# First weight blocks and x of an encoder layer loaded in smaller transfers, and two tiles of x converted earlier

## The chip, the cores and the metric

The kernel runs on all 8 cores of one Trainium2 chip, each core with its own 128 of the 1024 tokens. The metric is the device time of the slowest core in microseconds (us); the kernel before takes 336.73 us (median of 3 runs, 336.53 to 337.09). In the texts PE is the matmul engine (TensorE), ACT is ScalarE, DVE is VectorE and SP is the engine that issues nearly all transfers (SyncE).

## The reference

One encoder layer on x (1, 1024, 1024), float32. Only its first part is touched by the change: the input projection, the short gated convolution that reads three of its column groups, and the values of the differential attention.

```python
proj = x @ w_in[l]
qa, ka, va, qb, kb, vb, cb, cc, cu = jnp.split(proj, SPLIT_POINTS, axis=-1)
y_a = window_sink_attention(qa, ka, va, sink[l])
y_b = differential_attention(qb, kb, vb, lam, subln_g[l], lambda_init)
y_c = short_gated_conv(cb, cc, cu, conv_w[l])        # cb * conv3(cc * cu)
gates = jax.nn.sigmoid(x @ w_gate[l] + b_gate[l])
merged = (gates_0 * (y_a @ w_branch[l, 0]) + gates_1 * (y_b @ w_branch[l, 1])
          + gates_2 * (y_c @ w_branch[l, 2]))
x = layer_norm(ALPHA * x + merged @ w_out[l], ln1_g[l], ln1_b[l])
x = layer_norm(ALPHA * x + (silu(gate) * up) @ w_ffn_down[l], ln2_g[l], ln2_b[l])
```

## The kernel before

All weights come as blocks of 128 partitions by 2048 float32 (1 MiB), in the order in which they are used. SP loads them one after the other into a ring of six buffers, `raw[0]` to `raw[5]` (further buffers join late in the program); `load_block` (lines 802 to 814) first waits, on the semaphore `block_used`, until PE has used the block that was in the buffer. SP carries out its issues in order, so whatever stands behind a wait is issued after it.

Blocks 0 to 5 belong to the convolution: two blocks each of the projections cc, cu and cb, called conv 0 to conv 5 here. PE multiplies them in plain float32 with `xc`, the core's own 128 tokens and two tokens ahead of them: 16 matmuls a block (2 column groups of 128, 8 rows of 128 called kt), and each matmul shows as two records in the trace. Blocks 0 and 1 are loaded in pieces by `load_piece` (lines 830 to 832), which cover kt 0-1, 2-3, 4-7 of block 0 and kt 0-3, 4-7 of block 1 (`FIRST_KTS`), and PE goes through them row by row, waiting for each piece (lines 1460 to 1469). For blocks 2 to 5 PE waits for the whole block.

Block 6 is V: the first half of the values of the differential attention, for all 1024 tokens. From here on, products are made of three matmuls with split operands: ACT writes the high part (`w_hi`, line 912, `x_hi`, line 917), DVE subtracts it from the original for the low part (`w_lo`, line 1161, `x_lo`, line 1167), and PE multiplies high by high, high by low and low by high (lines 1404 to 1406). V's block is split in four parts, and x in tiles of 128 tokens, numbered 0 to 7. Tile 0 comes out of `xc`; tiles 1 to 7 are loaded by `load_x`: tile 1 alone, then 2 and 3, 4 and 5, 6 and 7 in one transfer each. PE makes one token tile j of V after the other (24 matmuls each, step `("v", 0, j)`) and waits for `x_lo` of tile j; before tile j it also waits until ACT has copied the sums of tile j-2 out (line 941). After tile 7 comes the first gate block (its first matmul is line 1659).

The order of the work on PE, ACT and DVE is one list of steps, written out in `Script.write`; each engine carries out those steps that are its own, in this order. The part that the change touches:

```python
for w, name in enumerate(("cc", "cu", "cb")):
    for part in range(2):
        take((name, part), split=False)
        if w == 2 and part:
            splits(1)
            do(("x", 0))
        do(("conv", w, part))
        leave((name, part))
take(("v", 0))
values(0, 0, 1)
do(("x", 1))
values(0, 1, 2)
```

`splits(1)` is the splitting of V's block, `("x", p)` the splitting of the p-th transfer of x, and `("conv", 2, 1)` on DVE and ACT is the gating of the last convolution result (lines 1196 and 932).

Of the kernel before, what the change touches and what calls it, by code (L numbers as in the profile page):

```python
# [24 lines left out]
PART = 128  # L25
# [20 lines left out]
X_PIECES = 4  # L46
FIRST_KTS = [(0, 2, 4, 8), (0, 4, 8)]
XC_KTS = (0, 8)
# [43 lines left out]
class Script:  # L92
# [20 lines left out]
    def do(self, *steps):  # L113
        self.steps += steps
# [34 lines left out]
    def write(self):  # L149
# [30 lines left out]
# [3 lines that stand above are left out]
                if w == 2 and part:  # L183

                    splits(1)
                    do(("x", 0))
                do(("conv", w, part))
                leave((name, part))

        take(("v", 0))  # L190
        values(0, 0, 1)
        do(("x", 1))
        values(0, 1, 2)
        do(("x", 2))
        values(0, 2, 4)
        do(("x", 3), ("picks",))
        for j in range(4, KT):
# [195 lines left out]


def ring_places():

    queue = [(n, None) for n in range(RING)]
    left = iter(SCRIPT.left)
    places, before, turns = [], [], []
    for b in range(len(BLOCKS)):  # L400
        queue[0:0] = [(n, None) for n in RING_GROWS.get(b, ())]
        if not queue:

            name = next(left)
            queue.append((places[AT[name]], name))
        n, last = queue.pop(0)
        turns.append(places.count(n) + 1)
        places.append(n)
        before.append(last)
    return places, before, turns  # L410
# [5 lines left out]
def build_program(nc):  # L416
# [14 lines left out]
    with ctx:  # L431
# [153 lines left out]
        raw_landed = [sem(f"raw_landed{n}") for n in range(RING + EARLY + MORE + LATE)]  # L585
        piece_landed = [[sem(f"piece{b}_{n}_landed") for n in range(len(kts) - 1)] for b, kts in enumerate(FIRST_KTS)]
        x_landed = [sem(f"x_landed{n}") for n in range(X_PIECES)]
        xc_landed = [sem(f"xc_landed{n}") for n in range(len(XC_KTS) - 1)]
# [114 lines left out]
        def slot(b):  # L703
            return RING_PLACE[b]

        def landed(b):

            return 16 * (RING_TURN[b] - (slot(b) < len(FIRST_KTS)))

# [91 lines left out]
        def _(sp):  # L801
# [14 lines left out]
            def load_x(p):  # L816
                first = 1 if p == 0 else 0
                sp.dma_start(x_raw[:, 2 * p + first:2 * p + 2, :, :], x_all[p][:, first:2]).then_inc(x_landed[p], 16)

# [10 lines left out]
            def load_piece(b, n):  # L830
                cols = slice(2 * PART * FIRST_KTS[b][n], 2 * PART * FIRST_KTS[b][n + 1])
                sp.dma_start(raw[b][:, cols], weights[b][:, cols]).then_inc(piece_landed[b][n], 16)

            load_x_conv(0)
            for n in range(len(FIRST_KTS[0]) - 1):
                load_piece(0, n)
            for n in range(len(FIRST_KTS[1]) - 1):
                load_piece(1, n)
            for b in range(len(BLOCKS)):
                if b >= len(FIRST_KTS):  # L840
                    load_block(b)
                if b == AT["cu", 0]:

                    sp.wait_ge(bias_cleared, 1)
                    for row in (0, LOW_ROWS):
                        sp.dma_start(bias_raw[row:row + len(UNITS), :], gate_bias).then_inc(bias_landed, 16)
                if b == AT["cu", 0]:
                    sp.dma_start(taps_in[:, :, :], taps).then_inc(taps_landed, 16)
                elif b == AT["v", 0]:
                    load_x(0)  # L850
                    load_x(1)
                    load_x(2)
                elif b == AT["v", 0] + 1:
                    load_x(3)
                elif b == AT["v", 0] + 2:
# [38 lines left out]
        def _(act):  # L894
            for step in SCRIPT.steps:
                k, a = step[0], step[1:]
                if k == "hi":
                    s, = a
                    b = SPLITS[s]
                    act.wait_ge(raw_landed[slot(b)], landed(b))  # L900
                    hi = w_hi[SCRIPT.hi_buffer[s]]
# [6 lines left out]
                    elif s >= SPLIT_BUFFERS + MORE:  # L908

                        act.wait_ge(b_scored, B_HEADS)  # L910
                    for cols in split_parts(s):
                        act.activation(hi[:, cols], raw[slot(b)][:, cols], ACT.Copy).then_inc(split_hi, 1)  # L912
                elif k == "x":
                    p, = a
                    act.wait_ge(x_landed[p], 16)
                    for t in (2 * p, 2 * p + 1) if p else (1,):
                        act.activation(x_hi[:, t, :, :], x_raw[:, t, :, :], ACT.Copy).then_inc(x_hi_made, 1)
# [188 lines left out]
        def _(dve):  # L1106
# [46 lines left out]
            for step in SCRIPT.steps:  # L1153
# [9 lines left out]
                elif k == "x":  # L1163
                    p, = a
                    for t in (2 * p, 2 * p + 1) if p else (1,):
                        dve.wait_ge(x_hi_made, t + 1)
# [234 lines left out]
        def _(pe):  # L1401
# [49 lines left out]
            for step in SCRIPT.steps:  # L1451
                k, a = step[0], step[1:]
                if k == "conv":
# [5 lines left out]
                    products = [(c, kt) for c in range(2) for kt in range(KT)]  # L1459
                    if b < len(FIRST_KTS):  # L1460

                        products.sort(key=lambda product: product[1])
                    else:
                        pe.wait_ge(raw_landed[slot(b)], landed(b))
                    for c, kt in products:
                        if b == c == 0 and kt in XC_KTS:
                            pe.wait_ge(xc_landed[XC_KTS.index(kt)], 16)
                        if b < len(FIRST_KTS) and c == 0 and kt in FIRST_KTS[b]:
                            pe.wait_ge(piece_landed[b][FIRST_KTS[b].index(kt)], 16)
# [384 lines left out]
```

## Time and profile before

| what | value |
| --- | --- |
| time, median of 3 runs | 336.73 us |
| the profiled execution, its own time | 336.86 us |
| its span, slowest core (core 3) | 335.1 us |
| spans of the 8 cores | 333.3 to 335.1 us |
| PE busy | 323.1 us (96%) |
| DVE busy, ACT busy | 235.0 us, 207.1 us |
| loaded from HBM | 80.26 MB, 241 GB/s over the span |
| PE clock granted | 0.997 of full on core 3 |

The span runs from a core's first instruction to its last; the time has 336.86 - 335.1 = 1.76 us around the span of the slowest core. A timeline row gives the start, the duration from the first to the last instruction of the row, engine, line, operation, output and input, and in brackets how long the engine had been idle and what ended that. The duration of a transfer is counted from its issue by SP to its landing.

### The profile page before, as it was taken

Reading aid. Unit: us, or ns where it says so; the run is one execution under the profiler, and the core shown is the slowest. Engines: PE = TensorE matmul, PEld = TensorE weight load, DVE = VectorE, ACT = ScalarE, POOL = GpSimd, SP = SyncE. Lnnn points to the kernel's source line nnn. Section 1 sums busy time; section 2 is a strip of 40 time slices with the busy share of each in tenths; the row PEclk is TensorE's granted clock in tenths of the full one; section 3 lists DMA queues with packets and bytes.
Section 4 is the critical chain, followed back from the end, with each engine's and each line's share of the span. In section 5 each row is a group of like instructions: output and inputs, shape, how many; then the busy total and the mean of one; then the engine's idle time right before and its main releaser. Section 6 shows DMA issues by size and latency. Waiting matters only on the chain.

```text
span 335.1 us, 4698 instructions; the slowest of 8 cores (333.3 to 335.1 us)
## 1 busy us (share of the span) xinstructions
PE 323.1 (96%) x1850; PEld 278.7 (83%) x1850; DVE 235.0 (70%) x321; ACT 207.1 (62%) x301; POOL 3.1 (1%) x14
## 2 busy tenths in 40 slices
PE   8699999999999999999999999999999999999992
PEld 4699999878988888888899998887888888888872
DVE  1026858689864247768872855898899998887784
ACT  2004668767658126686774768957799777776530
POOL 3000000000000000000000000000000000000000
PEclk9999999999999999999999999999999999999998
DMA  7999995999940030333555999999999999999201
GB/s 187 289 334 381 315 348 183 327 308 338 347 164 0 2 114 11 127 125 119 200 199 189 239 346 320 320 333 327 342 336 339 344 339 340 334 339 315 93 0 65
DMA packets 12432, 81.09 MB, mean 242 GB/s; under 512 B 1517, under 2 KB 1518, under 8 KB 3322
## 3 DMA queue, kind: packets, MB, share of 16 engines
q1 hardware_dynamic: 12410, 80.79, 72.4%
q8 instruction: 15, 0.25, 0.3%
q14 instruction: 7, 0.06, 0.1%
HBM read 80.26 MB, written 0.52 MB: 241 GB/s over the span
## 4 chain that ended last, share of the span: by engine, by line
PE 74%; DMA 14%; DVE 6%; ACT 4%; issue 2%; SPq 0%; ACTq 0%; DVEq 0%
PE pair L1404 21%; PE pair L1406 21%; PE pair L1405 20%; DMA raw<-weights 14%; PE pair L1444 3%; DVE w_lo L1161 3%; ACT w_hi L912 3%; PE pair L1630 2%; PE pair L1608 1%; PE pair L1605 1%; PE pair L1567 1%; PE pair L1471 1%; PE pair L1418 1%; PE pair L1423 1%; PE pair L1419 1%
## 5 line engine op out<-in xcount | busy, mean ns | idle before, releaser
L1161 DVE TENSOR_TENSOR w_lo<-raw,w_hi 128x1024 fp32r<-128x1024 f32 (+1 forms) x116 | 133.4, 1202 | 29.5 <-ACT w_hi L912 29.3
L912 ACT ACTIVATE w_hi<-raw 128x1024 fp32r<-128x1024 f32 (+1 forms) x116 | 114.1, 1039 | 16.3 <-DMA raw<-weights 11.4
L1405 PE MATMUL pair<-w_lo,x_hi 128*128 128x512 f32 (+1 forms) x272 | 92.3, 339 | 0.0
L1404 PE MATMUL pair<-w_hi,x_hi 128*128 128x256 f32 (+1 forms) x252 | 85.3, 338 | 0.2 <-DVE x_lo L1167 0.2
L1406 PE MATMUL pair<-w_hi,x_lo 128*128 128x256 f32 (+1 forms) x252 | 84.6, 336 | 0.0
L1405 PEld LDWEIGHTS pair<-w_lo,x_hi 128*128 128x128 f32 x272 | 51.6, 190 | 5.6
L1404 PEld LDWEIGHTS pair<-w_hi,x_hi 128*128 128x128 f32 x252 | 47.8, 190 | 5.0 <-issue 0.4
L1406 PEld LDWEIGHTS pair<-w_hi,x_lo 128*128 128x128 f32 x252 | 47.8, 190 | 4.9
L1404 PE MATMUL pair<-x_hi,w_hi 128*128 128x512 f32 (+1 forms) x80 | 29.9, 374 | 0.0
L1406 PE MATMUL pair<-x_hi,w_lo 128*128 128x512 f32 (+1 forms) x80 | 29.5, 369 | 0.0
L1405 PE MATMUL pair<-x_lo,w_hi 128*128 128x512 f32 (+1 forms) x80 | 29.4, 368 | 0.0
L1471 PE MATMUL pair<-xc,raw 128*128 128x130 f32 (+1 forms) x192 | 22.5, 277 | 2.6 <-DMA raw<-weights 2.6
L1471 PEld LDWEIGHTS pair<-xc,raw 128*128 128x128 f32 x192 | 21.9, 191 | 3.3 <-DMA raw<-weights 3.0
L1283 DVE TENSOR_TENSOR keys<-pair,keys 64x512 fp32r<-64x512 f32 x16 | 11.0, 688 | 17.3 <-ACT keys L1011 17.0
L1404 PE MATMUL pair<-w_hi,h_hi 128*128 128x512 f32 (+1 forms) x48 | 18.9, 393 | 0.7 <-DVE h_lo L1386 0.7
L1011 ACT ACTIVATE keys<-pair 64x512 fp32r<-64x512 f32 x16 | 9.5, 592 | 15.4 <-PE pair L1406 15.2
L1406 PE MATMUL pair<-w_hi,h_lo 128*128 128x512 f32 (+1 forms) x48 | 18.0, 374 | 0.0
L1405 PE MATMUL pair<-w_lo,h_hi 128*128 128x512 f32 (+1 forms) x48 | 17.9, 373 | 0.0
L1404 PEld LDWEIGHTS pair<-x_hi,w_hi 128*128 128x128 f32 x80 | 15.1, 189 | 2.6 <-issue 0.2
L1406 PEld LDWEIGHTS pair<-x_hi,w_lo 128*128 128x128 f32 x80 | 15.1, 188 | 2.6
L1405 PEld LDWEIGHTS pair<-x_lo,w_hi 128*128 128x128 f32 x80 | 15.1, 189 | 2.4
L941 ACT ACTIVATE values<-pair 128x256 f32<-128x256 f32 x16 | 6.1, 383 | 17.2 <-PE pair L1406 17.2
(207 smaller groups left out, 421.5 us busy)
## 6 DMA issues: line engine op xcount, KB each, us to landing
raw<-weights SPq DMA_DIRECT2D x68, 1024.0 KB, 14.7
x_raw<-x_all SPq DMA_DIRECT2D x3, 1024.0 KB, 24.1
norm_in<-norms SPq DMA_DIRECT2D x4, 512.0 KB, 16.5
raw<-weights SPq DMA_DIRECT2D x3, 512.0 KB, 11.1
xc<-x_conv SPq DMA_DIRECT2D x1, 520.0 KB, 4.6
raw<-weights SPq DMA_DIRECT2D x2, 256.0 KB, 5.6
x_raw<-x_all SPq DMA_DIRECT2D x1, 512.0 KB, 18.8
x_res<-x_own SPq DMA_DIRECT2D x1, 512.0 KB, 9.0
```

What stands on the lines that cost most here:

```text
L912: act.activation(hi[:, cols], raw[slot(b)][:, cols], ACT.Copy).then_inc(split_hi, 1)
L941: act.activation(values[:, j, cols], value_sums(part, j), ACT.Copy).then_inc(v_copied, 1)
L1011: act.activation(keys[h % 2][m][rows, halves(half)], pair[0][rows, halves(half)], ACT.Copy)\
L1161: dve.tensor_tensor(w_lo[slot(b)][:, cols], raw[slot(b)][:, cols], f32(hi[:, cols]), ALU.subtract)\
L1283: dve.tensor_tensor(keys[h % 2][m][map_rows(1 - m), halves(half)], pair[0][rows, halves(half)], f32(keys[h % 2][m][rows, halves(half)]), A ...
L1404: pe.matmul(sums, stat_hi, mov_hi, start=first, stop=False)
L1405: pe.matmul(sums, stat_hi, mov_lo, start=False, stop=False)
L1406: return pe.matmul(sums, stat_lo, mov_hi, start=False, stop=last)
L1418: pe.matmul(pair[1][:, halves(0)], x1_hi[:, kt, :], w_high[:, mov], start=kt == 0, stop=False)
L1444: ins = pe.transpose(sums[:, PART * n:PART * n + PART], tile, ident[:, :])
L1471: ins = pe.matmul(conv_sums(w, s, c, n_tok), raw[slot(b)][:, col:col + PART], xc[:, kt, tokens], start=kt == 0, stop=kt == KT - 1)
L1630: ins = pe.matmul(pair[1][:, HALF:HALF + PART], weights_t[:, j, :], values[:, j, PART * h:PART * h + PART], start=j == 0, stop=j == KT - 1)
```

## The change

The blocks of the convolution and V are loaded in more pieces: blocks 0 and 1 in four quarters each (kt 0-1, 2-3, 4-5, 6-7), blocks 2 to 5 and V in two halves each. PE waits for each piece in its first column group; ACT waits for V's two halves apart. x is loaded as tiles 1, 2 and 3 each by itself, then 4 and 5, then 6 and 7, in the same order of bytes as before. In the list of steps, the splitting of tile 2 moves ahead of the last convolution step, and that of tile 3 takes the place that tiles 2 and 3 had.

```diff
-FIRST_KTS = [(0, 2, 4, 8), (0, 4, 8)]
+FIRST_KTS = [(0, 2, 4, 6, 8)] * 2 + [(0, 4, 8)] * 4
+X_TILES = ((1,), (2,), (3,), (4, 5), (6, 7))
+BY_ROWS = 2
...
-                    do(("x", 0))
+                    do(("x", 0), ("x", 1))
                 do(("conv", w, part))
...
         values(0, 0, 1)
-        do(("x", 1))
+        do(("x", 2))
         values(0, 1, 2)
-        do(("x", 2))
+        do(("x", 3))
         values(0, 2, 4)
-        do(("x", 3), ("picks",))
+        do(("x", 4), ("picks",))
...
+IN_PIECES = {**dict(enumerate(FIRST_KTS)), AT["v", 0]: (0, 4, 8)}
...
             for b in range(len(BLOCKS)):
-                if b >= len(FIRST_KTS):
+                if b not in IN_PIECES:
                     load_block(b)
+                elif b:
+                    if RING_BEFORE[b] is not None:
+                        sp.wait_ge(block_used, used(RING_BEFORE[b]))
+                    for n in range(len(IN_PIECES[b]) - 1):
+                        load_piece(b, n)
...
                     for cols in split_parts(s):
+                        if b in IN_PIECES and cols.start // (2 * PART) in IN_PIECES[b]:
+                            act.wait_ge(piece_landed[b][IN_PIECES[b].index(cols.start // (2 * PART))], 16)
                         act.activation(hi[:, cols], raw[slot(b)][:, cols], ACT.Copy).then_inc(split_hi, 1)
...
-                    if b < len(FIRST_KTS):
+                    if b < BY_ROWS:
 
                         products.sort(key=lambda product: product[1])
-                    else:
-                        pe.wait_ge(raw_landed[slot(b)], landed(b))
                     for c, kt in products:
...
-                        if b < len(FIRST_KTS) and c == 0 and kt in FIRST_KTS[b]:
+                        if c == 0 and kt in FIRST_KTS[b]:
                             pe.wait_ge(piece_landed[b][FIRST_KTS[b].index(kt)], 16)
```

SP's queue at the start, before. `raw_50` to `raw_55` are the ring's six buffers; `raw_50` comes twice, for block 0 and for V.

```order
L828 DMA xc<-x_conv 128x1040
L832 DMA raw_50<-weights 128x512 x2
L832 DMA raw_50<-weights 128x1024
L832 DMA raw_51<-weights 128x1024 x2
L814 DMA raw_52<-weights 128x2048
...
L814 DMA raw_55<-weights 128x2048
L814 DMA raw_50<-weights 128x2048 [waits block_used]
L818 DMA x_raw<-x_all 128x1024
L818 DMA x_raw<-x_all 128x2048 x2
```

And the same queue now:

```order
L833 DMA xc<-x_conv 128x1040
L837 DMA raw_50<-weights 128x512 x4
L837 DMA raw_51<-weights 128x512 x4
L837 DMA raw_52<-weights 128x1024 x2
...
L837 DMA raw_55<-weights 128x1024 x2
L837 DMA raw_50<-weights 128x1024 [waits block_used]
L837 DMA raw_50<-weights 128x1024
L823 DMA x_raw<-x_all 128x1024 x3
L823 DMA x_raw<-x_all 128x2048
```

The order of the bytes is the same; there are seven more issues ahead of V's first half and eight ahead of tile 1.

ACT's queue from V's splitting on, before (`x_hi` rows are tile 1, then tiles 2 and 3):

```order
L912 ACTIVATE w_hi_62<-raw_50 128x512 [waits raw_landed0]
L912 ACTIVATE w_hi_62<-raw_50 128x512 x3
L917 ACTIVATE x_hi<-x_raw 128x1024 [waits x_landed0]
L932 ACTIVATE yc_hi<-conv 128x256 [waits conv_gated]
L941 ACTIVATE values<-pair 128x256 [waits v_summed]
L917 ACTIVATE x_hi<-x_raw 128x1024 [waits x_landed1]
L917 ACTIVATE x_hi<-x_raw 128x1024
```

And now:

```order
L924 ACTIVATE w_hi_62<-raw_50 128x512 [waits piece6_0_landed]
L924 ACTIVATE w_hi_62<-raw_50 128x512
L924 ACTIVATE w_hi_62<-raw_50 128x512 [waits piece6_1_landed]
L924 ACTIVATE w_hi_62<-raw_50 128x512
L929 ACTIVATE x_hi<-x_raw 128x1024 [waits x_landed0]
L929 ACTIVATE x_hi<-x_raw 128x1024 [waits x_landed1]
L944 ACTIVATE yc_hi<-conv 128x256 [waits conv_gated]
L953 ACTIVATE values<-pair 128x256 [waits v_summed]
L929 ACTIVATE x_hi<-x_raw 128x1024 [waits x_landed2]
```

Tile 2 now stands ahead of `yc_hi` and of the copy of the first values; on DVE its `x_lo` stands ahead of the last gating in the same way.

## Rows read from the trace of the kernel before

**Rows 1.** Spans and granted clock of cores 3 and 5.

```profile
core 3: 335.1 us, clock 0.997
core 5: 334.4 us, clock 0.998
```

**Rows 2.** PE's timeline on core 3, convolution.

```profile
7.16 1.95 PE L1471 MATMUL pair<-xc,raw 128*128 128x130 f32 x16
10.32 2.06 PE L1471 MATMUL pair<-xc,raw 128*128 128x130 f32 x16 [1.22 <-DMA raw<-weights]
13.77 18.47 PE L1471 MATMUL pair<-xc,raw 128*128 128x130 f32 x160 [1.39 <-DMA raw<-weights]
```

**Rows 3.** The same on core 4 (first row) and core 5 (second row), last wait.

```profile
20.81 10.99 PE L1471 MATMUL pair<-xc,raw 128*128 128x130 f32 x96 [1.29 <-DMA raw<-weights]
17.87 14.99 PE L1471 MATMUL pair<-xc,raw 128*128 128x130 f32 x128 [1.60 <-DMA raw<-weights]
```

**Rows 4.** PE's timeline on core 3: V's tiles 0 and 2, first gate block.

```profile
32.00 0.36 PE L1404 MATMUL pair<-w_hi,x_hi 128*128 128x256 f32 x1
...
38.17 0.36 PE L1404 MATMUL pair<-w_hi,x_hi 128*128 128x256 f32 x1 [0.18 <-DVE x_lo L1167]
...
55.52 0.40 PE L1659 MATMUL pair<-bias_rows,picks 128*128 128x512 f32 x1
```

**Rows 5.** ACT's timeline on core 3, from V's splitting on.

```profile
30.36 2.20 ACT L912 ACTIVATE w_hi<-raw 128x512 fp32r<-128x512 f32 x4 [0.78 <-DMA raw<-weights]
32.46 1.04 ACT L917 ACTIVATE x_hi<-x_raw 128x1024 fp32r<-128x1024 f32 x1
...
35.45 0.37 ACT L941 ACTIVATE values<-pair 128x256 f32<-128x256 f32 x1
35.72 2.00 ACT L917 ACTIVATE x_hi<-x_raw 128x1024 fp32r<-128x1024 f32 x2
```

**Rows 6.** DVE's timeline on core 3: tile 1, last gating, tiles 2 and 3.

```profile
33.54 1.23 DVE L1167 TENSOR_TENSOR x_lo<-x_raw,x_hi 128x1024 fp32r<-128x1024 f32 x1
34.68 0.42 DVE L1196 TENSOR_TENSOR conv<-pair,conv 128x256 f32<-128x256 f32 x1
...
36.80 2.36 DVE L1167 TENSOR_TENSOR x_lo<-x_raw,x_hi 128x1024 fp32r<-128x1024 f32 x2 [0.79 <-ACT x_hi L917]
```

**Rows 7.** Tile 1 of x on core 3: SP's issue, and from issue to landing.

```profile
12.78 0.59 SPq L818 DMA_DIRECT2D x_raw<-x_all  x1
x_raw<-x_all SPq DMA_DIRECT2D x1, 512.0 KB, 18.8
```

**Rows 8.** The same on core 5.

```profile
13.09 0.64 SPq L818 DMA_DIRECT2D x_raw<-x_all  x1
x_raw<-x_all SPq DMA_DIRECT2D x1, 512.0 KB, 19.6
```

**Rows 9.** Tiles 2 and 3 of x on core 3, from issue (13.4) to landing.

```profile
x_raw<-x_all SPq DMA_DIRECT2D x1, 1024.0 KB, 20.7
```

**Rows 10.** Transfers in four stretches: core 3 at 20:26, 28.5:30, 6:10; core 0 at 7.5:8.

```profile
DMA packets 273, 2.01 MB, mean 335 GB/s; under 512 B 29, under 2 KB 29, under 8 KB 29
DMA packets 141, 0.64 MB, mean 426 GB/s; under 512 B 19, under 2 KB 19, under 8 KB 107
DMA packets 300, 0.96 MB, mean 240 GB/s; under 512 B 37, under 2 KB 37, under 8 KB 300
DMA packets 91, 0.19 MB, mean 377 GB/s; under 512 B 13, under 2 KB 13, under 8 KB 91
```

**Rows 11.** Busy time by engine at 180:190, core 3; last columns: DMA share, GB/s.

```profile
180.00:190.00 10.00, 10.00 (x74) 9.48 (x73) 5.53 (x5) 6.34 (x8) 0.00 (x0) 1.00 0.80 211
```

**Rows 12.** All of PE's own waits on core 3 from 60 us on.

```profile
PE pair L1444 <- DVE x L1142: 0.8, 2, 0.5
PE pair L1404 <- DVE h_lo L1386: 0.7, 1, 0.7
```

**Rows 13.** ACT's timeline near the end, core 3.

```profile
310.96 2.01 ACT L912 ACTIVATE w_hi<-raw 128x1024 fp32r<-128x1024 f32 x2 [1.95 <-DMA raw<-weights]
```

More of the change, by code:

```diff
@@ L585, in build_program @@
         raw_landed = [sem(f"raw_landed{n}") for n in range(RING + EARLY + MORE + LATE)]
-        piece_landed = [[sem(f"piece{b}_{n}_landed") for n in range(len(kts) - 1)] for b, kts in enumerate(FIRST_KTS)]
-        x_landed = [sem(f"x_landed{n}") for n in range(X_PIECES)]
+        piece_landed = {b: [sem(f"piece{b}_{n}_landed") for n in range(len(kts) - 1)] for b, kts in IN_PIECES.items()}
+        x_landed = [sem(f"x_landed{n}") for n in range(len(X_TILES))]
         xc_landed = [sem(f"xc_landed{n}") for n in range(len(XC_KTS) - 1)]
@@ L706, in landed @@
         def landed(b):
-            return 16 * (RING_TURN[b] - (slot(b) < len(FIRST_KTS)))
+            return 16 * sum(slot(n) == slot(b) and n not in IN_PIECES for n in range(b + 1))
         def used(name):
@@ L816, in load_x @@
             def load_x(p):
-                first = 1 if p == 0 else 0
-                sp.dma_start(x_raw[:, 2 * p + first:2 * p + 2, :, :], x_all[p][:, first:2]).then_inc(x_landed[p], 16)
+                t, n = X_TILES[p][0], len(X_TILES[p])
+                sp.dma_start(x_raw[:, t:t + n, :, :], x_all[t // 2][:, t % 2:t % 2 + n]).then_inc(x_landed[p], 16)
             def load_norm(n):
@@ L830, in load_piece @@
             def load_piece(b, n):
-                cols = slice(2 * PART * FIRST_KTS[b][n], 2 * PART * FIRST_KTS[b][n + 1])
-                sp.dma_start(raw[b][:, cols], weights[b][:, cols]).then_inc(piece_landed[b][n], 16)
+                cols = slice(2 * PART * IN_PIECES[b][n], 2 * PART * IN_PIECES[b][n + 1])
+                sp.dma_start(raw[slot(b)][:, cols], weights[b][:, cols]).then_inc(piece_landed[b][n], 16)
             load_x_conv(0)
@@ L836, in _ @@
                 load_piece(0, n)
-            for n in range(len(FIRST_KTS[1]) - 1):
-                load_piece(1, n)
             for b in range(len(BLOCKS)):
-                if b >= len(FIRST_KTS):
+                if b not in IN_PIECES:
                     load_block(b)
+                elif b:
[3 more added lines that the diff above has]
+                        load_piece(b, n)
                 if b == AT["cu", 0]:
@@ L852, in _ @@
                     load_x(2)
+                    load_x(3)
                 elif b == AT["v", 0] + 1:
-                    load_x(3)
+                    load_x(4)
                 elif b == AT["v", 0] + 2:
@@ L899, in _ @@
                     b = SPLITS[s]
-                    act.wait_ge(raw_landed[slot(b)], landed(b))
+                    if b not in IN_PIECES:
+                        act.wait_ge(raw_landed[slot(b)], landed(b))
                     hi = w_hi[SCRIPT.hi_buffer[s]]
@@ L915, in _ @@
                     act.wait_ge(x_landed[p], 16)
-                    for t in (2 * p, 2 * p + 1) if p else (1,):
+                    for t in X_TILES[p]:
                         act.activation(x_hi[:, t, :, :], x_raw[:, t, :, :], ACT.Copy).then_inc(x_hi_made, 1)
@@ L1164, in _ @@
                     p, = a
-                    for t in (2 * p, 2 * p + 1) if p else (1,):
+                    for t in X_TILES[p]:
                         dve.wait_ge(x_hi_made, t + 1)
```

## The prediction

> **What bounds the kernel now.** I read the spans of the cores first. Core 3 is the slowest at 335.1 us and core 5 next with 334.4 [rows 1]; the metric is the slowest core, so both have to be followed. Then the waits of PE. From 60 us to the end PE waits 1.5 us in all [rows 12], so the kernel is bound by PE from there on, and a shift of PE's work at 55.52 us, where the first gate block begins [rows 4], should arrive at the end nearly whole. What is left is the start, read in PE's timeline: PE stands still 1.22 us before block 0's last piece and 1.39 us before block 1's first [rows 2], then runs through 160 records in 18.47 us, 0.1139 us a record if the overlap at the end is left out (32.00 - 13.77 = 18.23 us [rows 2, 4]). Two records are a matmul, 0.228 us; a block of 16 takes 3.65 us. Other cores have their last wait later: core 4 before block 3, 1.29 us, and core 5 before block 2, 1.60 us [rows 3]. V's tiles take (55.52 - 38.17) / 6 = 2.89 us each [rows 4], and tile 2 waits for `x_lo`: 38.17 is 6.17 us after tile 0 began, where two tiles need 5.78, so 0.39 us are lost around tile 2, of which the trace names 0.18.
>
> **The change, part by part.** *Blocks 0 to 5 in smaller pieces.* A piece lands when its last byte does, whatever is behind it, so the last quarter or half of a block comes when the larger piece came before; what changes is how much PE still has to do then. On core 3 the first half of block 1 started PE at 13.77, with 8 matmuls on it. Now quarter 0 has come earlier, and at 13.77 only quarter 1's 4 matmuls of that half are open: 4 x 0.228 = 0.91 us less work behind the same landing. On core 4 and 5 the last wait was for a whole block; now 4 matmuls of its first column group run on the first half, and the gain is the same 0.91 us, as long as the first half is there that much earlier (0.52 MB at 335 GB/s [rows 10] are 1.56 us, enough). So PE reaches V at 31.09 on core 3, and on core 5 at 32.61 - 0.91 = 31.70 (its convolution ends at 17.87 + 14.99 = 32.86 [rows 3], and on core 3 V began 0.24 us before the modelled end, 13.77 + 18.47 against 32.00 [rows 2, 4]).
>
> *V in halves.* V's block landed at 30.36, where ACT's idle time ended [rows 5]. PE needs its first of four parts, which takes ACT 0.65 and DVE about 0.68 us: 31.7. Without the halves this would eat most of the 0.91. The first half lands 1.2 to 1.6 us before the second (0.52 MB at 426 or 335 GB/s [rows 10]), 29.1 at the latest, so the first part is ready at 30.4, before PE comes at 31.09; the third part is ready at 31.7, and PE needs it at 31.09 + 1.45 = 32.5. This costs nothing and is a cover for the first term.
>
> *Tile 1.* It lands at 12.78 + 18.8 = 31.6 [rows 7]. Before, ACT took it up at 32.46, because V's four parts had begun only at 30.36 [rows 5]. Now the parts are done at 31.5, and ACT takes it at 31.6. ACT and DVE took 33.54 + 1.23 - 32.46 = 2.31 us for it [rows 5, 6], and PE started 0.14 us after `x_lo` in the case of tile 2 (36.80 + 1.23 = 38.03 to 38.17 [rows 4, 6]). PE can begin tile 1 at 31.6 + 2.45 = 34.05; from V's start it would be 31.09 + 2.89 = 33.98. So tile 1's landing is what ends the gain: 0.07 us of a wait on core 3.
>
> *Tile 2 ahead.* Tiles 2 and 3 landed at 13.4 + 20.7 = 34.1 [rows 9]; tile 2 by itself should come halfway from 31.6, at 32.85. ACT is free of tile 1 at 32.65, so `x_hi` is done at 33.9, `x_lo` at 35.2, and PE needs it at 34.05 + 2.89 = 36.94. The wait at 38.17 goes, and PE gains 38.17 - 36.94 = 1.23 us by then. What is late next is the copy of tile 0's sums, which PE needs for tile 2: behind `x_lo` stand the gating (0.42 [rows 6]), `yc_hi` (0.42) and the copy (0.37 [rows 5]), with hand-overs some 1.3 us, so 36.5. It has 0.4 us to spare. Tile 3 follows on ACT at 36.5 and is ready at 38.8, one us before its use at 39.8. The later tiles are less pressed, since their transfers stand where they stood.
>
> *More issues and completions.* SP has seven more issues ahead of V, at most 0.6 us each by tile 1's row, so 4.2 us. Even if V's issue moved by all of that, its transfer would still be queued behind others, as tile 1's 18.8 us from issue to landing show [rows 7]. The cover is that backlog of four to five blocks; if it were gone, each us of issue would be one of landing. The completions of eight more transfers ahead of tile 1 cost little: 29 packets of under 512 B (a transfer's completions) pass in 6 us that move 335 GB/s [rows 10]. I take nothing for them, bounded by 0.3 us.
>
> *Do smaller pieces flow as fast?* The rows of a half block are 4 KB, of a quarter 2 KB, against 8 KB in a whole block. This is the unknown, bounded from both sides. A stretch with only 8 KB rows moves 335 GB/s; one where tile 1's 4 KB rows are the larger part moves 426; quarters alone on core 0 move 377; the slowest stretch, core 3 with the first two blocks in flight, moves 240 [rows 10]. The five halved blocks ahead of tile 1 are 5.24 MB: 15.6 us at 335, 21.8 at 240, 12.3 at 426. So tile 1 could land 6 us later or 3 us earlier. I take no change: both neighbours in size are at least as fast, and core 0's 377 falls in the same microseconds in which core 3 is slow, so that stretch is slow by something else than size.
>
> The Trainium skill speaks against this part (DMA: Bandwidth & Descriptors, section Bandwidth): batch transfers to 1 MiB or more for 75% of peak. By the page's fit of 2.0 us and the bytes at 436 GB/s, a half block by itself would move 164 GB/s, and the sum would be a loss of more than 10 us (an estimate). The trace's overlapping transfers do not agree: 377 GB/s with quarters [rows 10].
>
> **The sum.** Core 3: V's end moves from 55.52 to 34.05 + 7 x 2.89 = 54.28, by 1.24 us. Core 5: tile 1 lands at 13.09 + 19.6 = 32.7 [rows 8], PE begins it at 35.15 instead of 35.50 (32.61 + 2.89); with its tile 2 wait gone some 0.4 us in all, 334.4 to 334.0. Core 3 comes to 335.1 - 1.2 = 333.9. The slowest is then at 334.0, 1.1 us under 335.1. Later transfers wait for buffers that PE frees: the DMA share is 0.80 at 180 to 190 us [rows 11], so the last long stream too starts earlier when PE does. Against the profiled execution of 336.86 the sum is 335.76; that execution lies 0.13 above the median, so I say **335.7 us**.
>
> **The rivals.** *The gain ends at tile 1.* If x lands some tenths later than I take it, or the slowest core is one whose tile 1 is as late as core 5's plus core 3's slow end, PE gives back at tile 1 what it won: 0.3 to 0.5 us remain, 336.4. For it: the margin at tile 1 is nil on both cores. Against it: core 3 has won by tile 2 anyway.
>
> *The end is bound by transfers.* On core 3 ACT waits 1.95 us for a weight block at 311 [rows 13], and PE loses 0.7 us to it [rows 12]. If that stream did not start earlier, core 3 would keep its end: 336.8. Against it stands the share of 0.80 just before [rows 11].
>
> *Smaller pieces flow slower, the other side.* At 290 GB/s, halfway between 240 and 335, 5.24 MB take 18.1 us, 2.5 more. Tile 1 lands at 34.1, PE begins it at 36.55 and tile 2 at 39.44, against 38.17 before: 1.3 us slower, 338.1. It decides from 1.3 us of delay, that is below 310 GB/s. For it: 240 GB/s in the one stretch with the first pieces in flight. Against it: 377 and 426. The skill's rule above is this rival at its extreme.
>
> *More than forecast.* If the halves flow at 400 GB/s as the stretch with 4 KB rows, PE is held only by the start, 335.2.
>
> **How the numbers follow.** A measurement of this kernel can tell about 0.2% (0.7 us) from no change. Forecast (335.4 to 336.05) 0.50; more than forecast 0.12; the gain ends at tile 1, 0.20; the end bound by transfers 0.07; slower pieces 0.11, nearly all of it above 337.4. Faster: 0.50 + 0.12 = 0.62. Same: 0.27. Slower: 0.11. The range takes in all but the last case and the fringe of the best: 335.1 to 336.8.
>
> **What would show it.** On PE: waits of under 1 us in quarters in blocks 0 and 1, V's start near 31.1 on core 3, no wait before tile 2, the first gate block near 54.3. On ACT: `w_hi` of V begun near 29, in two pairs, and tile 1 taken up as it lands at 31.6. On DVE: tile 2's `x_lo` straight after tile 1's. The forecast is wrong if tile 1 lands after 32.5, if a stretch of 20 to 26 us moves clearly under 335 GB/s, or if PE's waits after 60 us grow over 1.5 us.

## The result, and the profile after

The change makes the kernel slower: 341.35 us (median of 8 runs) against 336.75 us before (median of 8), ratio 1.0123 with a 95% interval of 1.0106 to 1.014, about 4.1 us. Two of the eight executions took 357 us in a slower state of the chip, in which the kernel before can fall too; the ratio, here and below, leaves such executions out. The profiled execution took 340.14 us. Of its cores, these four are read below:

```profile
core 2: 338.2 us, clock 0.998
core 3: 334.7 us, clock 0.996
core 4: 336.8 us, clock 0.988
core 5: 336.6 us, clock 0.997
```

Core 3, the slowest before, is now the fastest. Core 2 is the slowest. Its PE timeline, rows with a wait, V's first matmul and the first gate block (columns as in [rows 2, 4]):

```profile
9.57 4.74 PE L1481 MATMUL pair<-xc,raw 128*128 128x130 f32 x40 [0.29 <-DMA raw<-weights]
15.45 1.16 PE L1481 MATMUL pair<-xc,raw 128*128 128x130 f32 x8 [1.14 <-DMA raw<-weights]
17.56 14.94 PE L1481 MATMUL pair<-xc,raw 128*128 128x130 f32 x128 [0.95 <-DMA raw<-weights]
32.26 0.36 PE L1416 MATMUL pair<-w_hi,x_hi 128*128 128x256 f32 x1
...
34.38 0.39 PE L1416 MATMUL pair<-w_hi,x_hi 128*128 128x256 f32 x1 [0.44 <-DVE w_lo L1173]
...
38.04 0.39 PE L1416 MATMUL pair<-w_hi,x_hi 128*128 128x256 f32 x1 [1.97 <-DVE x_lo L1179]
...
42.31 0.39 PE L1416 MATMUL pair<-w_hi,x_hi 128*128 128x256 f32 x1 [1.14 <-ACT values L953]
...
59.68 0.40 PE L1669 MATMUL pair<-bias_rows,picks 128*128 128x512 f32 x1
```

The first gate block begins at 59.68; before, no core was later than 55.84 with it. Behind it nothing differs: from there to the end of the span are 278.5 us (before 278.5 to 279.6 on the eight cores), and PE's waits from 60 us on are one row, half of [rows 12]:

```profile
PE pair L1456 <- DVE x L1154: 0.8, 2, 0.5
```

So the whole loss lies in the first 60 us. Core 2 reaches the first gate block 4.5 us later than before (59.68 against 55.17). The same core before:

```profile
15.99 14.79 PE L1471 MATMUL pair<-xc,raw 128*128 128x130 f32 x128 [0.21 <-DMA raw<-weights]
30.58 0.39 PE L1404 MATMUL pair<-w_hi,x_hi 128*128 128x256 f32 x1
...
34.22 0.39 PE L1404 MATMUL pair<-w_hi,x_hi 128*128 128x256 f32 x1 [0.51 <-DVE x_lo L1167]
37.83 0.36 PE L1404 MATMUL pair<-w_hi,x_hi 128*128 128x256 f32 x1 [0.47 <-ACT values L941]
```

So 1.7 us are lost ahead of V (32.26 against 30.58): the 128 records of blocks 2 to 5 begin at 17.56 instead of 15.99, because the first half of block 2 comes later than the whole block came before. Most of the rest is lost in V's tiles: 0.44 us for `w_lo`, 1.97 instead of 0.51 ahead of tile 1, 1.14 instead of 0.47 ahead of tile 2. ACT on core 2 shows what the tiles wait for (compare [rows 5]):

```profile
29.75 1.14 ACT L924 ACTIVATE w_hi<-raw 128x512 fp32r<-128x512 f32 x2
32.97 1.15 ACT L924 ACTIVATE w_hi<-raw 128x512 fp32r<-128x512 f32 x2 [2.08 <-DMA raw<-weights]
35.68 1.06 ACT L929 ACTIVATE x_hi<-x_raw 128x1024 fp32r<-128x1024 f32 x1 [1.55 <-DMA x_raw<-x_all]
38.88 1.06 ACT L929 ACTIVATE x_hi<-x_raw 128x1024 fp32r<-128x1024 f32 x1 [2.15 <-DMA x_raw<-x_all]
41.57 0.42 ACT L944 ACTIVATE yc_hi<-conv 128x256 fp32r<-128x256 f32 x1 [1.63 <-DVE conv L1208]
41.89 0.36 ACT L953 ACTIVATE values<-pair 128x256 f32<-128x256 f32 x1
```

Each of V's second half, tile 1 and tile 2 ends an idle time of ACT of 1.55 to 2.15 us, and the releaser is a transfer. PE's wait at 42.31 is the same thing at one remove: the copy of tile 0's sums (41.89) stands in ACT's order behind the late tile 2. The transfers, core 2 at 26 to 34 us:

```profile
DMA packets 556, 2.05 MB, mean 256 GB/s; under 512 B 58, under 2 KB 58, under 8 KB 554
```

Nearly all its packets are under 8 KB, and the 16 engines are busy 99% of these 8 us. They move 256 GB/s; before, seven of the eight cores moved 351 to 380 in the same stretch (core 2: 288).

Core 4 loses time in a second way. Its last wait in the convolution, and the stretches of 2 us around it (columns as in [rows 11], clock third from the end):

```profile
17.41 16.38 PE L1481 MATMUL pair<-xc,raw 128*128 128x130 f32 x128 [1.93 <-DMA raw<-weights]
```

```profile
16.00:18.00 2.00, 0.59 (x5) 0.59 (x6) 0.00 (x0) 0.00 (x0) 0.00 (x0) 1.00 1.00 311
18.00:20.00 2.00, 2.00 (x12) 1.77 (x11) 0.00 (x0) 0.00 (x0) 0.00 (x0) 0.56 1.00 390
20.00:22.00 2.00, 2.00 (x12) 2.00 (x12) 0.00 (x0) 0.00 (x0) 0.00 (x0) 0.58 1.06 406
22.00:24.00 2.00, 2.00 (x20) 2.00 (x19) 0.86 (x4) 0.00 (x0) 0.00 (x0) 1.00 1.05 260
```

After PE had stood 1.93 us, the granted clock was 0.56 and 0.58 for 4 us, close to the lower of the two levels. The same 128 records take 16.38 us there and 14.94 on core 2, so that costs some 1.4 us. Core 7 shows nearly the same (0.74 and 0.50 after a wait of 2.41 us). Core 3 had a wait of 1.36 us and no such drop.

### The profile page after: what moved, and what is told of

Read it like the earlier page. It is cut to its first block, busy times and chain, and to the rows that moved or that the text cites. A ratio compares the mean times of both kernels' runs of the same rounds, so it can differ in the third digit from the quotient of the medians.

```text
span 338.2 us, 4707 instructions; the slowest of 8 cores (334.7 to 338.2 us)
## 1 busy us (share of the span) xinstructions
PE 323.7 (96%) x1850; PEld 279.1 (83%) x1850; DVE 235.2 (70%) x321; ACT 206.6 (61%) x301; POOL 3.1 (1%) x14
## 4 chain that ended last, share of the span: by engine, by line
PE 82%; DMA 7%; SPq 4%; ACT 3%; DVE 2%; issue 1%; ACTq 0%; DVEq 0%
PE pair L1416 24%; PE pair L1418 23%; PE pair L1417 23%; DMA x_raw<-x_all 7%; PE pair L1456 3%; SPq L837 3%; PE pair L1640 2%; ACT w_hi L924 2%; PE pair L1615 1%; PE pair L1618 1%; PE pair L1577 1%; PE pair L1430 1%; PE pair L1435 1%; PE pair L1431 1%; DVE y L1154 0%
## 5 line engine op out<-in xcount | busy, mean ns | idle before, releaser
L1173 DVE TENSOR_TENSOR w_lo<-raw,w_hi 128x1024 fp32r<-128x1024 f32 (+1 forms) x116 | 133.4, 1202 | 30.9 <-ACT w_hi L924 30.6
L1481 PEld LDWEIGHTS pair<-xc,raw 128*128 128x128 f32 x192 | 21.9, 191 | 3.4 <-DMA raw<-weights 3.2
L1029 ACT ACTIVATE prob<-prob,low 128x1024 f32<-128x1024 f32 x8 | 9.2, 1151 | 12.0 <-DVE low L1311 12.0
## 6 DMA issues: line engine op xcount, KB each, us to landing
x_raw<-x_all SPq DMA_DIRECT2D x3, 512.0 KB, 21.9
```

Of the source, the lines that this page charges most:

```text
L1029: act.activation(prob[h % 2][m][:, :], prob[h % 2][m][:, :], ACT.Exp, scale=-1.0, bias=low[:, h, m:m + 1], accum_out=den[:, h, m:m + 1]).t ...
L1173: dve.tensor_tensor(w_lo[slot(b)][:, cols], raw[slot(b)][:, cols], f32(hi[:, cols]), ALU.subtract)\
L1481: ins = pe.matmul(conv_sums(w, s, c, n_tok), raw[slot(b)][:, col:col + PART], xc[:, kt, tokens], start=kt == 0, stop=kt == KT - 1)
```

## The experiments

The theory to begin with: smaller pieces flow slower, so everything behind them comes late. Its rivals: the moved steps of x do the harm, or only the quarters do. Ratios are to the kernel before, run beside each on the same chip, with the 95% interval.

| run | what it is | ratio |
| --- | --- | --- |
| e1 | before + the x steps and single tiles | 1.000 [0.9979, 1.002] |
| e2 | before + blocks 0, 1 in quarters | 1.006 [1.004, 1.0081] |
| e3 | before + blocks 2 to 5 in halves | 1.0054 [1.0033, 1.0075] |
| e4 | before + V in halves | 1.0075 [1.0047, 1.0103] |
| e5 | change, weight pieces contiguous | 1.0046 [1.0024, 1.0068] |
| e6 | before, blocks 2 to 5 as 2 x 64 partitions | 1.0211 [1.0174, 1.0247] |
| e7 | before, blocks 2 to 5 in rows of 4 KB, one transfer | 1.0037 [1.0018, 1.0055] |
| e8 | before, two pieces fewer | 1.0004 [0.9993, 1.0015] |
| e9 | change, weights and x contiguous | 0.9969 [0.995, 0.9987] |
| e10 | e1 contiguous | 0.9964 [0.9947, 0.9982] |
| e11 | e10 with two pieces fewer | 0.9972 [0.9949, 0.9994] |
| e12 | change, blocks 2 to 5 in quarters too | 1.0217 [1.0183, 1.0252] |
| e13 | before, whole blocks with 8 KB gaps | 1.0011 [0.9995, 1.0028] |
| e14 | before, contiguous | 0.9982 [0.9971, 0.9993] |
| e15 | e12 contiguous | 1.0001 [0.9987, 1.0015] |
| e16 | e14 + blocks 2 to 5 in halves | 0.9991 [0.9978, 1.0003] |
| e17 | change, rows 10 KB apart | 0.9976 [0.9957, 0.9994] |
| e18 | change, rows 16 KB apart | 1.0167 [1.0133, 1.02] |

"Contiguous" means that the bytes of one piece, or of one tile of x, lie one behind the other in memory. In the kernel and in the change a block is stored partition by partition, 8 KB each, so that a half reads 128 rows of 4 KB, and a quarter 128 rows of 2 KB, that start 8 KB apart; a single tile of x is the same, 4 KB in 8.

**Parts of the change, e1 to e4.** Each is the kernel before with one table (or, for e1, the tiles and steps of x) as in the change; below in the order e1, e2, e3, e4.

```diff
+X_TILES = ((1,), (2,), (3,), (4, 5), (6, 7))
...
+FIRST_KTS = [(0, 2, 4, 6, 8)] * 2 + [(0, 8)] * 4
...
+FIRST_KTS = [(0, 2, 4, 8), (0, 4, 8)] + [(0, 4, 8)] * 4
...
+IN_PIECES = {**dict(enumerate(FIRST_KTS)), AT["v", 0]: (0, 4, 8)}
```

In the texts of these four runs the letters stand for the theories that they state; from e5 on, C is the one of gaps.

> The kernel before with only the x part of the change: tiles 1, 2 and 3 of x in transfers of their own, tile 2 split ahead of the last gating. Theory A (the halved blocks make the queue slower and x lands late; the steps of x are harmless): as fast as before or up to 0.2% faster, 336.1 to 336.8 us, tile 2's wait of about 0.4 us gone, first gate block near 55.1 on the slowest core. Theory B (the order of the steps does the harm, ACT waits for tile 2 and the copy of V's sums comes late): slower by 2 to 4 us, with PE waiting for ACT's copy before tile 2.

> The kernel before with only blocks 0 and 1 in quarters. Theory A (halved blocks 2 to 5 and V are the cause): within 0.2% of before, 336.2 to 337.2 us. Theory C (the 2 KB rows of the quarters are the cause, since they come first and delay all that follows): slower by 2 to 4 us, V's first tile and tile 1 of x later by as much.

> The kernel before with only blocks 2 to 5 in halves. Theory A: slower by 2 to 4 us, 338.5 to 340.5 us; the stretch from 18 to 31 us moves under 310 GB/s where before moved 340 to 370, and tile 1 of x lands 2 to 4 us later. Theory C: as before, 336.2 to 337.2.

> The kernel before with only V's block in halves. Theory A by share (one halved block of five): 0.3 to 1 us slower or hidden, 336.6 to 337.6, with tile 1 of x landing about 0.5 us later. If the harm needed only the V block, it would be slower by 2 us or more.

Each kind of splitting costs by itself, V's alone 0.75%, so neither theory A nor theory C holds alone. The three add up to 1.9%, more than the change's 1.2%, so their costs overlap. The moved steps of x cost nothing in the median (e1), but they are not harmless when tile 2 comes late. In e1's profiled execution, the slowest of its ten (340.14 us), ACT on core 5 idled 3.03 us for tile 2, and PE stood 2.02 us for the copy behind it, which is theory B's sign (core 7: 1.63 us):

```profile
37.19 1.06 ACT L929 ACTIVATE x_hi<-x_raw 128x1024 fp32r<-128x1024 f32 x1 [3.03 <-DMA x_raw<-x_all]
40.20 0.37 ACT L953 ACTIVATE values<-pair 128x256 f32<-128x256 f32 x1
40.61 0.39 PE L1416 MATMUL pair<-w_hi,x_hi 128*128 128x256 f32 x1 [2.02 <-ACT values L953]
```

No run has all the pieces of the change with the steps of x in their old place, so the share of the moved steps in the loss is not measured. In e4 one core of each pair pays (cores 0 and 2 of these rows, and cores 4 and 7):

```profile
core 0: 337.2 us, clock 0.993
core 1: 333.2 us, clock 0.997
core 2: 337.1 us, clock 0.997
core 3: 333.5 us, clock 0.994
```

**Which property of a piece costs, e5 to e8.** First the load of a piece in e5 (the host lays the pieces out so); then e6's and e7's load of blocks 2 to 5, and e8's table.

```diff
-sp.dma_start(raw[slot(b)][:, cols], weights[b][:, cols])
+first, last = (2 * PART * kt for kt in IN_PIECES[b][n:n + 2])
+piece = weights[b].rearrange("p c -> (p c)")[PART * first:PART * last].rearrange("(p c) -> p c", p=PART)
+sp.dma_start(raw[slot(b)][:, first:last], piece)
...
+rows = slice(64 * n, 64 * n + 64)
+sp.dma_start(raw[slot(b)][rows, :], weights[b][rows, :])
...
+halves_of = weights[b].rearrange("p c -> (p c)").rearrange("(n p c) -> p n c", n=2, p=PART)
+sp.dma_start(raw[slot(b)][:, :].rearrange("p (n c) -> p n c", n=2), halves_of)
...
+FIRST_KTS = [(0, 4, 8), (0, 8)] + [(0, 8)] * 4
```

> The changed kernel, with the bytes of every piece (quarters and halves of blocks 0 to 5, halves of V's first block) laid one behind the other in memory, so that a piece reads 256 KB or 512 KB in one run instead of 128 rows with gaps of 4 or 6 KB; transfers, their order and the rows written stay. C, the gaps between the rows make pieces slow: the pair's rate at 22 to 30 us comes back from 508 to 624 to over 680 GB/s, V's second half is taken up before 31.5 us, the ratio falls from 1.0123 to 1.003 or less. A, the number of transfers is what costs, and D, short rows on the SBUF side: ratio 1.010 to 1.014 as before.

> The kernel before, with blocks 2 to 5 each as two transfers of 64 partitions, rows of 8 KB as in a whole block, PE waiting for both: four more transfers, no shorter row, no work begun earlier. A, the number of transfers costs: ratio 1.004 to 1.007, as with halves of those blocks (1.0054). D, row length costs: 0.998 to 1.002.

> The kernel before, with blocks 2 to 5 each as one transfer of 256 rows of 4 KB (the two halves laid one behind the other in memory): no more transfers, but twice the rows, each half as long. D, row length costs: ratio 1.004 to 1.007, V taken up at 30.2 to 31.6 us as with halves. A, the number of transfers costs: 0.998 to 1.002.

> The kernel before, with block 0 in halves instead of a half's two quarters and a half, and block 1 whole: two transfers fewer. PE must then wait longer for block 0's first half and for block 1 (before: 1.22 and 1.39 us on core 3). If every transfer less speeds the queue by as much as each of e3's four slowed it (0.5% over four, 0.4 us each), 0.8 us come back against at most 0.9 us of PE's later start: ratio 0.998 to 1.002. If splitting costs nothing at the start and only the moment of the slow stretch matters, PE's later start shows alone: 1.002 to 1.005.

e5 takes two thirds of the loss away with the same transfers and the same rows in the buffer, so neither number nor length makes that part. Its ratio stayed over the 1.003 expected; what is still late is x (tile 1 taken up at 31.8 to 33.2 us), which has its gaps. e8 shows nothing to gain from fewer pieces. e6 fell out of both theories: its stretch at 20 to 24 us, with 64-partition transfers, moves 227 to 242 GB/s on the eight cores, with the DMA engines fully busy and rows of 8 KB (core 2, 20 to 24 us):

```profile
DMA packets 139, 0.91 MB, mean 227 GB/s; under 512 B 28, under 2 KB 28, under 8 KB 28
```

So e6 measures something of its own. The Trainium skill (SBUF — State Buffer, section "Door 1: The DMA port swizzle") says that the bandwidth goes by how many of 16 ports the partitions reach, and that partitions 0 to 63 reach eight of them; by its 435 GB/s for 16 ports that is an estimate of 218, and the row's 227 is near it. e7 looked like the price of length; see below.

**Gaps in x too, and the dose, e9 to e12.** e9, e10 and e11 have e5's layout and the first edit below for a single tile of x. e9 has the change's tables; those of e10, e11 and e12 follow. V is whole in e10 and e11; e12 has the change's layout.

```diff
-x_all[t // 2][:, t % 2:t % 2 + n]
+two = x_all[t // 2].rearrange("p t k o -> (p t k o)").rearrange("(t p k o) -> t p k o", t=2, p=PART, k=KT)
+two[t % 2:t % 2 + 1].rearrange("t p k o -> p t k o")
...
+FIRST_KTS = [(0, 2, 4, 8), (0, 4, 8)] + [(0, 8)] * 4
...
+FIRST_KTS = [(0, 4, 8), (0, 8)] + [(0, 8)] * 4
...
+FIRST_KTS = [(0, 2, 4, 6, 8)] * 6
```

> The changed kernel, with the bytes of every piece and of tiles 1, 2 and 3 of x laid one behind the other in memory (in e5 the tiles still had gaps of 4 KB). C, gaps make transfers slow: the pair's rate at 26 to 34 us rises from e5's 564 and 574 to over 640 GB/s, tile 1 is taken up before 31.5 us on most cores (e5: 31.8 to 33.2), the ratio falls from 1.0046 to 1.001 or less. D, what e5 leaves is the price of short rows and of more transfers: 1.003 to 1.006.

> The kernel before with its pieces of blocks 0 and 1 (five transfers, as before) contiguous in memory, V whole, and x as in the change: tiles 1, 2 and 3 each whole and contiguous, tile 2 taken up ahead of the last convolution step. If the gaps were what made e1 (the x steps alone) come out at no gain, 0.994 to 0.998, with no PE wait ahead of tile 1 or 2 of over 0.3 us; if row length and number decide, 0.999 to 1.001.

> As e10, but with fewer pieces: block 0 in two contiguous halves, block 1 whole. From e8, where the first gate block began at 53.6 to 55.9 us without any PE wait at tile 1 or 2: the x steps have nothing to win here but 0.2 us, so 0.998 to 1.001, and at e10's side or above it if PE's later start costs more than the queue wins.

> The changed kernel with blocks 2 to 5 in quarters too: eight more transfers and 2 KB rows in place of 4 KB. Doubling the suspected cost: if every piece more costs as e3's did (0.54% for four), 1.0123 + 0.0108 = 1.02 to 1.025. If it is the first blocks, V and x alone that matter, 1.010 to 1.015.

With no gaps the changed kernel is faster than before by 0.3%, as theory C said; tile 1, though, was taken up at 31.7 to 32.8 us and not before 31.5. Core 3 of e9, ACT and PE:

```profile
30.03 2.41 ACT L929 ACTIVATE w_hi<-raw 128x512 fp32r<-128x512 f32 x4 [1.87 <-DMA raw<-weights]
32.60 1.06 ACT L934 ACTIVATE x_hi<-x_raw 128x1024 fp32r<-128x1024 f32 x1 [0.15 <-DMA x_raw<-x_all]
34.41 1.06 ACT L934 ACTIVATE x_hi<-x_raw 128x1024 fp32r<-128x1024 f32 x1 [0.75 <-DMA x_raw<-x_all]
```

```profile
31.44 0.38 PE L1421 MATMUL pair<-w_hi,x_hi 128*128 128x256 f32 x1 [0.62 <-DVE w_lo L1178]
...
34.97 0.39 PE L1421 MATMUL pair<-w_hi,x_hi 128*128 128x256 f32 x1 [0.40 <-DVE x_lo L1184]
...
55.21 0.40 PE L1674 MATMUL pair<-bias_rows,picks 128*128 128x512 f32 x1
```

Core 2 of e9 at 26 to 34 us, against 256 GB/s in the change with nearly the same kind of packets:

```profile
DMA packets 682, 2.70 MB, mean 338 GB/s; under 512 B 76, under 2 KB 76, under 8 KB 628
```

**Gaps alone, and number and length without gaps, e13 to e16.** e13 reads blocks 2 to 6 from a second array with padding. e14 is e10 with the tiles and steps of x as before. e15 is e9 with the third edit below, e16 is e14 with the fourth.

```diff
+spread = given("spread", [5, PART, 2 * BLOCK])
...
+sp.dma_start(raw[slot(b)][:, :], spread[b - 2][:, :BLOCK])
...
+FIRST_KTS = [(0, 2, 4, 6, 8)] * 6
...
+FIRST_KTS = [(0, 2, 4, 8), (0, 4, 8)] + [(0, 4, 8)] * 4
```

> The kernel before, with blocks 2 to 5 and V's read from a second array in which every row of 8 KB is followed by 8 KB that is not read: same transfers, same rows of 8 KB, same bytes, only gaps. C, gaps between rows cost: ratio 1.004 to 1.012, the pair's rate at 10 to 22 us falls under before's 622 to 667 GB/s by 5 to 10%. D, it takes short rows for a loss: 0.998 to 1.002.

> The kernel before with its five pieces of blocks 0 and 1 and tile 1 of x contiguous in memory, nothing moved or split. If the layout gives all of e9's and e10's gain (0.9969, 0.9964): 0.996 to 0.998. If the x steps or the pieces give it: 0.999 to 1.001.

> e12 (blocks 0 to 5 in quarters, V in halves, the x steps; 1.0217) without gaps. C, only gaps cost: 0.996 to 0.999, as e9. A or D, number or length cost too, hidden in e9 by what the layout wins: 1.002 to 1.010, and PE waits of over 1 us around 17 to 20 us.

> e14 with blocks 2 to 5 in contiguous halves (e3's splitting, 1.0054 with gaps): C: within 0.1% of e14. A or D: 0.3 to 0.5% above e14.

e13 refutes the theory in its plain form: gaps of 8 KB between rows of 8 KB cost at most 0.3%, where 0.4 to 1.2% was forecast. e15 against e12 is its strongest support: same transfers, same rows, 1.0001 against 1.0217, though 1.0001 lies between the forecasts of the two theories. Number and length cost little where nothing has gaps: e15 is 0.3% over e9 for eight more transfers and 2 KB rows, e16 is 0.1% over e14, inside the intervals. And e14 shows that about half of e9's and e10's gain is the layout of what the kernel before already loads in pieces.

**The distance of the rows, e17 and e18.** The changed kernel; e17's padding is 512 elements (rows 10 KB apart), e18's 2048 (16 KB).

```diff
+PITCH = BLOCK + 512
+spread = given("spread", [len(IN_PIECES), PART, PITCH])
+x_all = given("x_all", [X_PIECES, PART, PITCH])
-weights[b][:, cols]
+spread[b][:, cols]
```

> The changed kernel, with blocks 0 to 6 and x stored with 2 KB of padding behind each partition's 8 KB, so that the rows of a piece are 10 KB apart instead of 8. E, the loss comes from all rows of a piece starting at the same place modulo 8 KB: it goes, ratio 0.997 to 1.003, no slow stretch at 26 to 34 us. F, short rows with gaps of any kind lose: 1.010 to 1.016 (the gaps are wider by 2 KB).

> The same with 8 KB of padding: rows 16 KB apart, starts at the same place modulo 8 KB as in the changed kernel. E: 1.010 to 1.02, as the changed kernel (1.0123). F: 1.010 to 1.016 as well; so only e17 tells the two apart, and this run shows whether padding by itself changes anything.

Theory F falls: with rows 10 KB apart, gaps wider than in the change, the loss is gone (0.9976, like e9). With 16 KB it is there (1.0167), though the amount of padding is the larger one. Core 2 of e17 and core 7 of e18, 26 to 34 us:

```profile
DMA packets 681, 2.65 MB, mean 332 GB/s; under 512 B 75, under 2 KB 75, under 8 KB 639
```

```profile
DMA packets 489, 1.82 MB, mean 227 GB/s; under 512 B 57, under 2 KB 57, under 8 KB 477
```

So the distance of the rows decides. The losing layouts have this in common: all rows of a transfer start at the same place modulo 8 KB and are shorter than 8 KB, so that the transfer touches only a half or a quarter of each 8 KB of addresses. Whole rows touch all of it, 8 KB apart as 16 KB apart (e13); with 10 KB the starts move on by 2 KB from row to row and touch all of it too. This is a reading of the layouts; no run looks into the memory, and e1, e2 and e7 do not follow from it (see "What stays open"). The Trainium skill (DMA: Bandwidth & Descriptors, section "Latency and other measured facts") reports lower rates at row pitches of large powers of two, full rate again with some KiB of padding, and names as unverified inference that the streams meet on the same memory channels. Our rows agree with the cure, at a pitch of only 8 KB; which part of the memory is the narrow one, no run here shows.

Rates by stretch. Worked out: the last column of the windows of each core, the two cores of a pair (0 and 1, 2 and 3, ...) added, mean of the four pairs, GB/s.

| stretch, us | 2-6 | 12-16 | 18-22 | 22-26 | 26-30 | 30-34 | 34-38 |
| --- | --- | --- | --- | --- | --- | --- | --- |
| before | 391 | 653 | 667 | 688 | 726 | 703 | 572 |
| e1 x steps only | 382 | 644 | 650 | 684 | 721 | 667 | 510 |
| e2 quarters only | 395 | 567 | 640 | 700 | 713 | 486 | 591 |
| change | 389 | 494 | 662 | 624 | 508 | 564 | 612 |
| e5 weights contiguous | 501 | 583 | 668 | 692 | 564 | 574 | 655 |
| e9 all contiguous | 486 | 594 | 644 | 685 | 636 | 686 | 674 |
| e10 e1 contiguous | 468 | 589 | 658 | 692 | 636 | 728 | 646 |
| e17 10 KB | 471 | 580 | 665 | 658 | 658 | 678 | 660 |
| e18 16 KB | 460 | 694 | 542 | 626 | 568 | 547 | 644 |

The change falls twice: to 494 at 12 to 16 us, while the halves that the convolution waits for are on their way, and to 508 and 564 at 26 to 34 us, with V's second half and tiles 1 and 2. Before has a slow stretch too, but at 34 to 38 us, behind tiles 1 to 3, and PE waits for nothing of it. In e9, e10 and e17 the late stretch is gone; at 12 to 16 us they lie at 580 to 594, between the change and before. e18 has its early one sooner, 446 at 10 to 12 us.

## Why the prediction was wrong

**The step that failed** is the answer to "Do smaller pieces flow as fast?", namely "I take no change". At 26 to 34 us they flow at 508 to 564 GB/s a pair where before moved 726 and 703 with mostly 8 KB rows, and at 12 to 16 us at 494 against 653; between, at 18 to 22 us, they do flow as fast (662 against 667). Tile 1 was taken up at 35.68 on the slowest core, as it landed, 3.8 us later than on the same core before (31.85), and at 33.54 at the earliest on any core. That is the prediction's own sign of being wrong, "if tile 1 lands after 32.5".

The argument for that step was that "both neighbours in size are at least as fast", 426 GB/s with 4 KB rows and 377 with quarters [rows 10]. Those rows are right, but each was one core's short stretch, looked at as a matter of size. In the same microseconds the neighbour in the pair was slow: core 2 moved 227 beside core 3's 426, core 1 moved 262 beside core 0's 377. So the trace of before held the counterexample, in the very transfer concerned, on core 2 at 26 to 30 us, while tile 1 was loaded:

```profile
DMA packets 208, 1.05 MB, mean 262 GB/s; under 512 B 22, under 2 KB 22, under 8 KB 138
```

More than half of its packets are tile 1's rows of 4 KB, and it moves 262 GB/s, not 426. The lower bound of 240 took in this case; choosing the middle on one core's evidence was the fault, and the case got a chance of 0.11 only.

**The rival "smaller pieces flow slower"** is what happened: its place (tile 1), its point of decision (310 GB/s; 256 came) and its sign were right. Its size was too small, 338.1 against 341.35: it took one late tile at full clock. The runs show more: the convolution's pieces, V's second half, tile 1 and tile 2 are each late, the copy behind tile 2 holds PE 1.14 us, and on two cores the wait in the convolution is followed by 4 us at a lower clock.

**The other steps**, tested where the pieces do flow (e9, core 3, since the forecast was written for core 3):

- V's start: forecast 31.09; e9 31.44, 30.3 to 31.4 over the cores, against 30.6 to 32.6 before. In the change itself 31.99 on core 3, nothing won, and 32.26 on core 2, 1.7 us lost. The part held that the last half of a block comes when the whole block came before; on core 2 even the first half of block 2 came 1.6 us later than that.
- V's first half ready early: forecast at 29.1 at the latest; e9 30.03 on core 3. So `w_lo` held PE 0.62 us, and the cover was too thin there.
- Tile 1: forecast taken up 31.6, PE 34.05; e9 32.60 and 34.97, with a wait of 0.40. The rival "the gain ends at tile 1" is this.
- Tile 2: the wait at 38.17 goes; in e9 it is gone on every core. In the change it came back as a wait for `values`, the very copy that the prediction named as next, with 0.4 us to spare; it had none once tile 2 was late. On core 2 PE had waited 0.47 us for that copy in the kernel before already.
- First gate block: forecast 54.28; e9 55.21 on core 3, 54.3 to 55.5 over the cores, against 54.8 to 55.8 before.
- The slowest core: the sum followed cores 3 and 5 and took 334.0 as the slowest, but cores 6 and 7 stood at 334.4 and core 2 at 334.2, and the trace of before has no wait at tile 2 on core 5 for the change to take away. In e9 core 6 is the slowest, at 334.4. (335.76 less 0.13 is also 335.6, not 335.7.)
- The end: a shift at the first gate block arrives whole; the rival "the end is bound by transfers" did not occur in the change or in any run read here.
- More issues and completions. SP needed 6.32 us for four issues of x on core 2, from 14.06 on, where I had at most 0.6 each by tile 1's row; in the kernel before, four issues of blocks had filled 6.61 us on core 3 already. But the transfers landed 21.9 us after their issue, so the backlog covered it, as forecast (e9 needed 5.86 us for the same four, without the loss):

```profile
14.06 6.32 SPq L823 DMA_DIRECT2D x_raw<-x_all  x4
x_raw<-x_all SPq DMA_DIRECT2D x3, 512.0 KB, 21.9
```

  The cost of the completions was bounded by 0.3 us: e15 has eight more transfers than e9, and shorter rows, for 0.3%, about 1.1 us. The bound was too low for quarters; for halves (e16) it holds.

The forecast's 335.7 is 0.997 of before. e9 measured 0.9969, so the sum fits the kernel whose pieces flow freely, but not for its reasons alone: e14 has 0.9982 by the layout without any of the change. What the change adds to it, 0.13% in e9 and 0.18% in e10, is inside the intervals of 0.2%, and the runs do not settle whether it adds anything.

The rule of batching cited in the prediction (Trainium skill, DMA: Bandwidth & Descriptors, section Bandwidth) would have given the right sign. It is not the mechanism: with the same sizes laid out contiguously the loss is not there (e9), and with 16 KB between rows it is (e18).

**What stays open.** How the distance of the rows slows the transfers. The slow stretches do not fall on the short rows alone. In e1 the single tiles with gaps came at 721 and 667 GB/s a pair (26 to 30, 30 to 34 us), and the pair fell to 510 only at 34 to 38, when most packets on every core were whole rows. In e2 PE had used up both blocks in quarters by 17 us, and yet the pair moved 486 at 30 to 34 us. Most packets there are whole rows (core 2):

```profile
DMA packets 147, 1.02 MB, mean 256 GB/s; under 512 B 17, under 2 KB 17, under 8 KB 27
```

So the layout of early pieces can slow a stretch far behind them, by a way that no run shows. e7 (256 rows of 4 KB in one transfer that hops 512 KB from row to row) costs 0.37%, though its starts lie at 0 and 4 KB modulo 8 KB in equal parts; by the reading above nothing would be lost. Why in e4 one core of each pair pays and the other doesn't was not tested, nor was the clock's share (no run kept PE busy through its waits), nor that of the moved steps of x.

## What to carry to other kernels

Before a load is split by columns, look at how the pieces lie in memory: with rows of 2 or 4 KB out of each 8 KB this kernel lost a fifth of a pair's rate in the stretch where it mattered, against the same pieces laid out contiguously (508 and 564 against 636 and 686), and 2 KB of padding to the row pitch gave it back as well. Where a prediction rests on a rate, read it on all cores and as the sum of a pair, in the same kind of transfer. And 0.4 us to spare behind a transfer that could be 4 us late are nothing to spare: price the second wait as well as the first.

## What the hardware showed that was not expected

- Layout alone, with the same transfers, is worth 2.1% (e15 against e12) and 0.2% even on the kernel before (e14); e10, at 0.9964, is the lowest ratio measured, e9, e11 and e17 lie within its interval.
- Transfers to 64 partitions ran at 227 to 242 GB/s a core with rows of 8 KB and busy DMA engines.
- A stretch of transfers can be slow with all 16 DMA engines busy: 556 packets in 8 us in the change, 682 in e9, of nearly the same size (99.3% and 99.5% of 128 us of engine time, so 229 and 187 ns each). The busy share of DMA did not tell the slow stretch from the fast one.
- The two cores of a pair are slow by turns. In the change core 0 moved 296 GB/s and core 1 187 at 26 to 30 us, then 207 and 338 at 30 to 34 us.
